# ScalarE's copy of the turned B moved from ahead of VectorE's chunk preparation to behind it, in a Mamba-2 + MoE layer in float32

**Profile.** How to read it: one execution, slowest core, us unless ns; L and a number is a source line. 1 busy time by engine, 2 the same in 40 slices (tenths; PEclk the granted TensorE clock), 3 DMA queues, 4 the chain that set the end, 5 groups by cost and what they waited for, 6 DMA issues and landing times. The chain is left out here.

```text
span 1639.6 us, 26389 instructions
## 1 busy us (share of the span) xinstructions
PE 1566.1 (96%) x7516; PEld 1268.6 (77%) x7516; DVE 1264.3 (77%) x2300; ACT 713.6 (44%) x1219; POOL 607.3 (37%) x746
## 2 busy tenths in 40 slices
PE   6899999999999999999999886999999999999996
PEld 5788888878888788888888775777777777777774
DVE  6668868768778688688687685888887888888883
ACT  5333222232333232332322442656656666666652
POOL 2221131131230321321311311355666656666664
PEclk9999999999999999999999996999999999999998
DMA  4122121221121221212211665799999999999992
GB/s 157 39 75 59 46 84 33 59 73 46 43 74 39 60 72 46 71 45 58 69 35 40 225 207 228 258 364 354 386 370 377 376 380 372 370 382 372 380 352 68
DMA packets 143298, 292.73 MB, mean 179 GB/s; under 512 B 21644, under 2 KB 72252, under 8 KB 143200
## 3 DMA queue, kind: packets, MB, share of 16 engines
q1 hardware_dynamic: 128208, 266.29, 46.3%
q0 software_dynamic: 14992, 25.22, 4.2%
HBM read 291.81 MB, written 25.30 MB: 193 GB/s over the span
## 5 line engine op out<-in xcount | busy, mean ns | idle before, releaser
L2007 DVE TENSOR_TENSOR gu_lo<-w_gu,gu_hi 128x1024 fp32r<-128x1024 f32 x256 | 306.9, 1223 | 53.6 <-ACT gu_hi L1850 42.9
L1283 PE MATMUL proj<-uTh,wl 128*128 128x512 f32 x768 | 308.6, 402 | 4.5 <-issue 4.3
L1285 PE MATMUL proj<-uTh,wh 128*128 128x512 f32 x768 | 301.0, 392 | 0.0
L1284 PE MATMUL proj<-uTl,wh 128*128 128x512 f32 x768 | 300.1, 391 | 0.0
L1850 ACT ACTIVATE gu_hi<-w_gu 128x1024 fp32r<-128x1024 f32 x256 | 261.2, 1053 | 61.2 <-PE g_ps L1921 36.7
L548 POOL TENSOR_TENSOR wl<-raw,wh 128x512 fp32r<-128x512 f32 x96 | 129.1, 1362 | 387.3 <-ACT wh L634 387.3
L1283 PEld LDWEIGHTS proj<-uTh,wl 128*128 128x128 f32 x768 | 144.9, 189 | 34.4 <-issue 5.0
L1285 PEld LDWEIGHTS proj<-uTh,wh 128*128 128x128 f32 x768 | 144.7, 188 | 31.7
L687 ACT ACTIVATE xbc<-v 128x512 f32<-128x512 f32 x64 | 40.5, 633 | 292.4 <-DVE v L999 292.4
L1284 PEld LDWEIGHTS proj<-uTl,wh 128*128 128x128 f32 x768 | 145.0, 189 | 28.9
L999 DVE SCALAR_TENSOR_TENSOR v<-xr,cw,v 128x512 f32<-128x512 f32 x192 | 146.1, 761 | 14.7 <-DVE v L999 0.5
(11 more groups left out here) (281 smaller groups left out, 3283.7 us busy)
## 6 DMA issues: line engine op xcount, KB each, us to landing
w_gu<-in_moe_w_gate_dram SPq DMA_DIRECT2D x128, 512.0 KB, 17.5
w_gu<-in_moe_w_up_dram SPq DMA_DIRECT2D x128, 512.0 KB, 17.5
w_d<-in_moe_w_down_dram SPq DMA_DIRECT2D x128, 512.0 KB, 17.4
raw<-in_ssd_w_in_dram SPq DMA_DIRECT2D x96, 256.0 KB, 3.5
E<-acum_dram SPq DMA_DIRECT2D x64, 256.0 KB, 3.5
raw<-in_ssd_w_out_dram SPq DMA_DIRECT2D x32, 256.0 KB, 2.9
hacc<-in_x_dram SPq DMA_DIRECT2D x8, 512.0 KB, 7.5
out_dram<-hacc SPq DMA_DIRECT2D x8, 512.0 KB, 3.9
```

What stands on the lines that cost most here:

```text
L1283: nc.tensor.matmul(out, al, bh, start=start, stop=False)
L1284: nc.tensor.matmul(out, ah, bl, start=False, stop=False)
L1285: return nc.tensor.matmul(out, ah, bh, start=False, stop=stop)
L2007: vec.tensor_tensor(wl[:, j % RING, :], weights.gate_up(b, j), wh[:, j % RING, :].bitcast(F32), ALU.subtract).then_inc(w_lo, 1)
```

**Old kernel.**

- median of 3 runs: 1646.09 us (1642.89 to 1646.17)
- the profiled execution: 1641.32 us, its span 1639.6 us, mean granted clock 0.983
- PE busy: 1566.1 us, 96% of the span
- DVE busy: 1264.3 us, 77%
- ACT busy: 713.6 us, 44%
- POOL busy: 607.3 us, 37%
- PE busy from 190 to 890 us: 97.2 to 99.6 us in each 100

**Reference program.**

```
xbc = silu(causal_dwconv(xbc, conv_w, conv_b));  xs, b_in, c_in = split(xbc)
x_dt = xs * dt
cb = einsum('bclgn,bcsgn->bcgls', cc, bc)                      # C B^T in a chunk
y_diag = einsum('bcgls,bgrcls,bcsgrp->bclgrp', cb, decay, x_dt)
states = einsum('bclgn,bgrcl,bclgrp->bcgrpn', bc, decay_states, x_dt)
y = y_diag + y_off + xs * d_skip;  yg = group_rms_norm(y * silu(z));  out = yg @ w_out
```

**Change tried.** ScalarE's `copy_b` waits for `cbm_done` of the chunk (VectorE has made xdt and cbm from the PSUM tile) where it waited for `tcb_done` (TensorE has written the tile). VectorE's `prep` waits for `tcb_done` in all chunks, where it waited for `btok_done` in all but chunk 7. No instruction is added or taken away.

```diff
             def copy_b(G, c):
                 if c == NT - 1:
                     return
-                wait(act, tcb_done, G, NT, c + 1)
+                wait(act, cbm_done, G, NT, c + 1)
                 wait(act, st_mm, G, NT - 1, states(c - 1))
                 nc.scalar.activation(btok[:, c % 2, :], tcb_ps[c % 2][:, 2, :], ACT.Copy).then_inc(btok_done, 1)
...
             def prep(G, c):
 
-                if c == NT - 1:
-                    wait(dve, tcb_done, G, NT, c + 1)
-                else:
-                    wait(dve, btok_done, G, NT - 1, states(c) + 1)
+                wait(dve, tcb_done, G, NT, c + 1)
                 wait(dve, y_mm, G, NT, c - 1)
```

**After the run.** New time over old: 1.0046, so close to no change.

| | before | after |
|---|---|---|
| median | 1646.01 us, 6 runs (1642.89 to 1647.52) | 1652.91 us, 6 runs (1651.34 to 1653.94) |
| ratio | | 1.0046 (95% interval 1.0033 to 1.0058) |
| the profiled execution | 1641.32 us, span 1639.6, clock 0.983 | 1653.74 us, span 1652.0, clock 0.979 |

The change makes the kernel slower by 6.9 us. The forecast was +4.8 us, 1650.9, with a range of 1643.5 to 1656.0.

A forecast was written before the change was run, and what follows sets the result against it. TensorE, busy 96% of the span, was taken as the bound. Terms -0.8 - 1.0 - 0.3 + 5.7 + 1.2 = +4.8 us on 1641.3 gave 1646.1, plus 4.8 to the median: 1650.9 us, range 1643.5 to 1656.

The forecast's parts named there:

- Rival A: The forecast itself: TensorE's wait for the weights in body 7 decides; 1649 to 1654 us; chance 0.55.
- Body 7: Copy behind cbm delays tile 5's weight pieces, GpSimd's pair and TensorE's unit: +5.7 us in seven groups (2.7 to 7.6).
- step 5: Body 7's last step: TensorE's unit, begun at 320.22, now starts at 320.94, effectively 321.05 with the refill: 0.83 us later.
- Rival B: GpSimd's pair isn't stretched, so body 7 costs 2.7 us; net +1.8, 1647.9 us, no difference; chance 0.22.
- rival D: More is late: GpSimd's rsqrt behind body 7's pair, the last group's router tiles; up to 5 us more, 1656; chance 0.10.
- The gains in the loop: VectorE earlier for the squares through body 2 (-0.8 us) and body 4 (-1.0 us), over seven groups.
- Body 2: VectorE's stall becomes a wait for y_ps before ysb: 0.13 us gained, not 0.40; -0.8 us in seven groups.
- Body 4: S and E run into GpSimd's pair, so E ends about where it did: 0.15 us gained, -1.0 us in seven groups.
- rival C: VectorE's idle reaches the squares, all 14 waits go (-9.5 us): 1640.2, or 1643.2 at body 7's forecast price; chance 0.13.
- The last group: Later copy delays ScalarE's exp, VectorE's E waits: 0.4 us in each of bodies 2, 3 and 4, +1.2 us.
- The opening: At the kernel's opening, xdt of chunk 1 moves by the copy: about 0.3 us gained, -0.3 us.
- The baseline: Terms were summed on the profiled execution, 1641.3 us; the median lies 4.8 us above it, so 4.8 us was added.

The follow-up runs named there:

- Experiment 1: The kernel before with the new order only for the chunk prepared in body 7 (chunk 8, seven times): 1652.36 us, ratio 1.0040.
- experiment 4: The changed kernel with body 7's two weight pieces of tile 5 ahead of ScalarE's copy of B: 1646.27 us, ratio 1.0003 to the kernel before.
- experiment 3: The kernel before with the new order everywhere but in body 7 and in bodies 2 to 5 of the last group: 1643.99 us, ratio 0.9984.
- experiment 9: Changed kernel, old order in last group's bodies 2 to 5, body 7's pieces right behind `gated`, tiles 2 and 3's pieces deferred to bodies 3 and 5: 1632.09 us.
- 10: The kernel before with only the pieces of tiles 2 and 3 deferred from bodies 2 and 4 to bodies 3 and 5: 1638.69 us, ratio 0.9956.
- Experiment 2: The kernel before with the new order only in bodies 2 to 5 of the last group: 1647.30 us, ratio 1.0005.
- kernels 5: The changed kernel with body 7's pieces right behind ScalarE's `gated` and the old order in the last group's bodies 2 to 5: 1643.95 us, ratio 0.9990.
- experiment 11: The kernel before run once more, unchanged, for the second trace of before: 1645.36 us, ratio 0.9998.
- experiment 8: The changed kernel run once more, unaltered, for a second trace: 1655.20 us, ratio 1.0059 to the kernel before.
- kernel 7: Changed kernel, old order in last group's bodies 2 to 5, body 7's pieces right behind `gated`, tiles 2 and 3's pieces behind VectorE's E: 1667.26 us, ratio 1.0129.
- kernel 6: The changed kernel with the pieces of tiles 2 and 3 made behind VectorE's E (`m_done`): 1681.10 us, ratio 1.0209 to the kernel before.

**Why the prediction was right, and where it was off.**

**Direction and mechanism: right.** Rival A, the forecast, is what happened. Experiment 1 puts +6.6 us on body 7 alone, experiment 4 takes the loss away by moving two pieces.

**Body 7, step by step** (with the 0.79 us taken off). The forecast had the copy at 317.05, the pieces at 317.20, GpSimd at 317.90, a pair of 2.99 us and the unit at 320.94; measured were 317.04, 317.21, 317.91, 2.97 us and 321.01. The first of these agrees by two small errors that cancel: cbm ended at 316.92, not 317.01, and the copy started 0.12 us behind it, not 0.04. The term came out at 6.1 us instead of 5.7. The mis-sized piece is in step 5: TensorE began 0.05 us behind the pair in the earlier trace rows, which I used, and 0.13 us behind it here, and in six groups that is 0.5 us; the seventh, 0.55 us for the forecast 0.70, takes some back. Rival B (the pair isn't stretched) is refuted by the same rows. Of rival D one half came: VectorE's hacc waits 12.7 us in 8 pieces for GpSimd's rsqrt behind the late pair, where it waited 5.4 us; but no wait of TensorE's follows from it, and D's 5 us did not come.

**The gains in the loop**: forecast -1.8 us, in the trace -1.4 (nearer -1.1 without what the old order shows too); experiment 3, with other small effects in it, gave -2.6 (-4.6 to -0.7). Body 2: right, that ysb's wait for y_ps takes the gain; TensorE got 0.08 to 0.12 us in five groups, 0.35 in the sixth (of which 0.27 is not the change's, see above) and nothing in the seventh, against 0.13 for each. Body 4: 0.03 to 0.05 in six groups and 0.20 in the seventh against 0.15; that E would run into the pair was right, and it ate nearly all. What the step did not see is how near its rival C was. I wrote that VectorE "runs on without a pause to the squares" and took its work as fixed. One of its products, the gate, was three times as long as it need be, and experiments 9 and 10 show that this and body 4's collision, more than the copy of B, hold the 8.0 us of the earlier trace rows: the waits go with the pairs' move in the old order as in the new. Rival C's prize exists (experiment 9 took 13.5 us), but the change is not its key.

**The last group**: forecast +1.2 us in three bodies of 0.4; the trace has 0.42, 0.41 and 0.42. Experiment 2's interval doesn't resolve it. The group's opening adds 0.6 us that I did not forecast. There every kernel stands about 3 us for GpSimd's wol, and all but kernels 5 and 9 then have a stretch at the lower clock whose length differs from trace to trace. The changed kernel has +0.6 in both its traces, with the longest such stretch; kernel 1, with the old order in that group and a stretch as long, +0.1; the second trace of before -0.5; kernel 4, with the new order there, -0.5; the others -0.2 to -2.2. So the new order in that group does not make the +0.6 by itself; whether it comes with body 7's wait stays open.

**The opening**: forecast -0.3 us. The start of the loop moved by +0.2 in the changed kernel, -0.4 in its second trace and +0.6 in the second trace of before: this term can't be read.

**The baseline**: the sum was made on an execution 4.8 us below the median. That was carried over rightly, and its reason is now partly known: the first trace of before had full clock at both loop rounds. The rest of its distance lies in the kernel's opening (0.6 us) and in the experts' part, from the first xTl on: 622.9 us in the first trace of before, 625.8 in the second, 626.5 in the changed kernel, 627.7 in kernel 9; it has no relation to the order in the mixer. A slip in the sums: the range's lower end, 1643.5, is called C's near end, which the sum of C puts at 1643.2.

**What stays open**: the terms found in the traces sum to 6.1 + 1.2 - 1.4 = +5.9 us, where the medians give +6.9 (and +8.9 for experiment 8). The last 1 to 3 us are within the intervals. The lower mean clock of the changed kernel's timed runs (0.978 against 0.980, experiment 11) is large enough for them, but no trace shows where in those runs it lay, nor what in the change would bring it.

**What to carry to other kernels.**

Before moving a step behind another on an in-order engine, list everything queued behind it and ask of each when its reader will want it; here a stall of 65 us in sum was worth 1 to 3 us, and two pieces of weights, 0.9 us late, cost 6 us. When an engine is late, look at the durations of its instructions and not only at its waits: an instruction that takes three times as long as its like is a wait that no list shows. And place GpSimd's two-operand work where the next thing wanted from VectorE is far off; moving two pairs of subtractions gave 7.2 us.

**What the runs showed of the hardware that was not expected.**

TensorE's clock fell to its lower level behind short pauses. Behind pauses of 1.88 to 2.52 us at the loop rounds it did so in some executions and not in others, of the same kernel (2.31 us: stayed at 1.00; 1.96 us in the same execution: 0.67 and 0.75 in the windows above). Behind the wait of 1.64 us for the squares at 413 us in kernel 7 it did, behind one as long at 178 us in the same trace it did not (1.00). Behind the waits of 0.97 us in body 7 of the changed kernel it did not, but length alone does not decide: it fell behind a wait of 1.03 us at 502 us in kernel 6 (0.57 from 504 to 508 us) and of 0.85 us at 937 us in kernel 2. One such stretch at a loop round costs 1.5 to 1.8 us, and kernel 7 lost about as much by the clock (some 14 us of its loop) as by the waits themselves. The Trainium skill, page "TensorE: Matmul & The Clock Gate", section "HAM oscillation — how this bites in real kernels", says that a wait in front of a burst of matmuls can make the burst start at the lower level. The rows agree, for waits shorter than the ones that the section describes, and not each time.

GpSimd's pair and VectorE's products with both operands in SBUF stretch each other. The pair took 2.54 us with one meeting late in it, and 2.70 to 2.72, 2.97, 3.27 and 3.33 us elsewhere; a VectorE product caught in it took 1.33 to 1.64 us instead of 0.68, or 1.49 instead of 0.42.
